# Projection, recurrent mixing, compression and sample dilated attention in one program

## The diff under test

Projection and mixer, and compression and dilated attention, are built into one block; the end of the first stage (wait for all stores, clears, barriers) is gone from between them, and all five groups of semaphores are cleared at the end of the block (`stage.close()`). The compression's programs are woven into the projection's by shifted keys (`tail`, `later`): the first weights' split on VectorE, the turn of unit 0, its high and low parts and the turn of the position rows come before the end of the projection; unit 1 is turned first thing behind it. The gathers of units 0 to 2 and the load of the first weights get earlier keys; the gather of unit 3 waits for the mixer's last normalization, that of unit 4 for the last product of the projection. The buffers are laid out so that what is used early overlaps with nothing that the projection still needs, with waits where it does. The six query transposes of the dilated attention move from ahead of the first product to behind it.

```diff
--- before.py
+++ after.py
-        yield start_of(5) + 18
+        yield start_of(5) + 14
...
-        yield start_of(5) + 19
+        yield start_of(5) + 16.5
...
+            if e in (0, 4):
+                c(dve.tensor_tensor(o, o, d, ALU.mult))
+                dve.sem_inc(self.free, 1)
+                dve.sem_inc(self.normed, 1)
+            else:
+                dve.tensor_tensor(o, o, d, ALU.mult).then_inc(self.free, 1)
...
-                proj.finish(sp)
-                sp.wait_ge(m["prompt_state_out"], 16)
...
+END = start_of(5) + 34
+
+
+def tail(x):
+
+    return start_of(5) + x - END
+
+
+def later(program):
+
+    for x in program:
+        yield x + END
...
+        self.pH = ps("pH", [P, 2, 512])
+        even = ps("pK0", [P, 512])
         self.pT = ps("pT", [P, 4, 512])
-        self.pH = ps("pH", [P, 2, 512])
-        self.pK = ps("pK", [P, 2, 512])
+        self.pK = (even, ps("pK1", [P, 512]))
...
+    def early_sync(self, sp):
+        a = self.a
+        yield tail(15)
+        self.mix.retired(sp)
+        self.proj.turned_stored(sp)
+        sp.dma_start(self.w2[:, :, :], a["phi_w2"][0].rearrange("v h d -> h v d")).then_inc(self.loaded, 16)
...
-        pool.wait_ge(self.idx, 1)
+        yield tail(21)
         for w, (s, c) in enumerate(self.work):
             if w < 3:
                 continue
-            if w >= self.NR:
+            if w == 3:
+                pool.wait_ge(self.mix.normed, 2)
+            elif w == 4:
+                yield 0
+                pool.wait_ge(self.proj.done, 2 * len(self.proj.tiles))
+            elif w >= self.NR:
                 pool.wait_ge(self.turned, self.read(w - self.NR))
-            gather_pages(pool, a, self.m["idx"], self.R(w), self.got[w % self.NR], s, c)
+            gather_pages(pool, a, self.m["pageidx"], self.R(w), self.got[w % self.NR], s, c)
...
-        yield -1
+        yield tail(21.2)
+        pe.wait_ge(self.mix.lvk, 4 * (NL - 1))
+        self.mix.retired(pe)
         turn(0)
-        yield -0.5
+        yield tail(22.2)
         pe.wait_ge(m["w1_in"], 32)
-        pe.transpose(pK[:, 0, 256:288], m["first_pe"][:, :], m["ident"][0:32, 0:32]).then_inc(self.pet, 1)
+        pe.wait_ge(self.proj.kept, self.proj.turn_mark(len(self.proj.tiles)))
+        pe.transpose(pK[0][:, 256:288], m["first_pe"][:, :], m["ident"][0:32, 0:32]).then_inc(self.pet, 1)
         for w in range(len(self.work)):
-            yield w
+            yield w if w else 0.05
...
+            if w < 2:
+                pe.wait_ge(self.proj.evac, 2 * len(self.proj.tiles) - 1 + w)
             hidden(w)
...
+            else:
+                act.wait_ge(self.mix.normed, w + 1)
...
-        yield -0.9
+        yield tail(21.4)
...
-        yield -2.9
+        yield tail(18.2)
         weights(0)
-        yield -0.8
+        yield tail(21.6)
+        dve.wait_ge(m["prompt_state_out"], 16)
         for x in self.keep_at(0):
             low(*x)
-        yield -0.45
+        yield tail(22.6)
...
+                yield 0.3
+                dve.wait_ge(self.proj.done, 2 * len(self.proj.tiles))
+                dve.tensor_copy(m["idx"][:, :, :], m["pageidx"][:, :, :]).then_inc(self.idx, 1)
                 yield 1.0
                 weights(1)
...
+    def early_sync(self, sp):
+        a, proj = self.a, self.cmp.proj
+        yield tail(15.5)
+        sp.dma_start(self.bias[:, :, :, :], a["c_dbias"]).then_inc(self.loaded, 16)
+        sp.wait_ge(self.cmp.mix.sample.back, 16)
+        proj.rows_stored(sp, max(n for n, x in enumerate(proj.tiles) if TILE0["qc"] <= x[1] < TILE0["qc"] + 6))
+        t = TILE0["qc"] * P
+        sp.dma_start(self.qf, a["PT"][t:t + 768, SEQ:NT].rearrange("(n p) t -> p n t", p=P)).then_inc(self.fl, 16)
...
-        yield 0.17
+        yield 0.25
         pe.wait_ge(self.fl, 16)
+        pe.wait_ge(cmp.proj.evac, 2 * len(cmp.proj.tiles))
+        pe.wait_ge(cmp.mix.free, cmp.mix.uses)
...
-        yield -0.4
+        yield 0.2
+        cmp.proj.rows_stored(dve, len(cmp.proj.tiles))
...
+def mix_and_compress(nc, a, m, proj, mix, cmp, dil):
+
+
+    with nc.Block() as block:
+
+        @block.sync
+        def _(sp):
+            weave(proj.sync(sp), mix.sync(sp), mix.early_sync(sp), later(cmp.early_sync(sp)), later(dil.early_sync(sp)))
+            proj.rows_stored(sp, len(proj.tiles))
+            cmp.sync(sp)
+            dil.sync(sp)
+
+        @block.gpsimd
+        def _(pool):
+            weave(mix.pool(pool), shift_caches(pool, proj, a, m["copied"]), mix.early_pool(pool), later(cmp.pool(pool)))
+
+        @block.tensor
+        def _(pe):
+            weave(proj.tensor(pe), mix.prepare_tensor(pe), mix.chunk_tensor(pe), mix.state_tensor(pe), mix.norm_tensor(pe),
+                  later(cmp.tensor(pe)), later(dil.tensor(pe)))
+
+        @block.scalar
+        def _(act):
+            weave(proj.scalar(act), mix.prepare_scalar(act), mix.chunk_scalar(act), mix.state_scalar(act), mix.norm_scalar(act),
+                  later(cmp.scalar(act)), later(dil.scalar(act)))
+
+        @block.vector
+        def _(dve):
+            weave(proj.vector(dve), mix.prepare_vector(dve), mix.chunk_vector(dve), mix.state_vector(dve), mix.norm_vector(dve),
+                  mix.sample.vector(dve, PROLOGUE + 8, 9.8), mix.early_vector(dve),
+                  later(cmp.vector(dve)), later(dil.vector(dve)), later(dil.join(dve)))
...
+                conditioning(nc, a, m)
+                proj = Projection(nc, a, m, stage, first)
+                mix = Mixer(nc, a, m, stage, first, proj)
+                mix.sample = SampleRecurrence(nc, a, m, mix.ot, sem_maker(nc, stage, "rws"), sb_maker(nc, first, "rws"))
...
+                with ExitStack() as space:
+                    cmp = Compression(nc, a, m, stage, space, mix)
+                    dil = Dilated(nc, a, m, stage, space, cmp)
+                mix_and_compress(nc, a, m, proj, mix, cmp, dil)
+                stage.close()
```

More of the change, by code:

```diff
@@ L316, with __init__ @@
     UNSTORED = ("kvc", "vc")
-    def __init__(self, nc, a, m, ctx):
-        sem, sb, ps = (f(nc, ctx, "inp") for f in (sem_maker, sb_maker, ps_maker))
+    def __init__(self, nc, a, m, ctx, space):
+        sem, sb, ps = sem_maker(nc, ctx, "inp"), sb_maker(nc, space, "inp"), ps_maker(nc, space, "inp")
         self.nc, self.a, self.m = nc, a, m
@@ L398, in emit, with rows_stored, turned_stored @@
                          self.pbs[DT:NS + 1:DT, f % 2, :]).then_inc(self.sstored[f % 2], 16)
-    def finish(self, sp):
+    def rows_stored(self, eng, last):
         for s in range(3):
-            sp.wait_ge(self.stored[s], 16 * len([n for n in self.stored_tiles if n % 3 == s]))
+            eng.wait_ge(self.stored[s], 16 * len([n for n in self.stored_tiles if n % 3 == s and n <= last]))
+    def turned_stored(self, sp):
         for s in range(2):
@@ L606, with __init__ @@
 class Mixer:
-    def __init__(self, nc, a, m, ctx, proj):
-        sem, sb, ps = (f(nc, ctx, "rw") for f in (sem_maker, sb_maker, ps_maker))
+    def __init__(self, nc, a, m, ctx, space, proj):
+        sem, sb, ps = sem_maker(nc, ctx, "rw"), sb_maker(nc, space, "rw"), ps_maker(nc, space, "rw")
         self.nc, self.a, self.m, self.proj = nc, a, m, proj
@@ L1208, in norm_vector @@
             dve.wait_ge(self.gated, i + 1)
-            dve.tensor_tensor(o, o, d, ALU.mult).then_inc(self.free, 1)
+            if e in (0, 4):
[4 more added lines that the diff above has]
+                dve.tensor_tensor(o, o, d, ALU.mult).then_inc(self.free, 1)
 class SampleRecurrence:
@@ L1327, with __init__ @@
     NX = 256 + SEQ // 16
-    def __init__(self, nc, a, m, ctx):
-        sem, sb, ps = (f(nc, ctx, "cmp") for f in (sem_maker, sb_maker, ps_maker))
+    def __init__(self, nc, a, m, ctx, space, mix):
+        sem, sb, ps = sem_maker(nc, ctx, "cmp"), sb_maker(nc, space, "cmp"), ps_maker(nc, space, "cmp")
+        self.mix, self.proj = mix, mix.proj
         self.nc, self.a, self.m = nc, a, m
@@ L1339, in __init__ @@
             n += 2 * self.nhalf(s)
-        self.w1h, self.w1l = sb("w1h", [P, 2, 16, P], F32R), sb("w1l", [P, 2, 16, P], F32R)
+        second_h, second_l = sb("w1h1", [P, 16, P], F32R), sb("w1l1", [P, 16, P], F32R)
+        low = sb_maker(nc, space, "sdi")
+        self.side_new = low("new", [P, 3, 2, DT, HD])
+        self.side_q = low("q", [P, 3, DT, HD])
+        self.side_bias, self.side_s = low("bias", [P, 3, DT, 36]), low("s", [P, 3, DT, 36])
+        self.side_o = low("o", [P, 3, DT, HD])
+        self.side_four = low("four", [DT, NS + P])
         self.w2 = sb("w2", [P, 2, HD])
@@ L1354, in __init__ @@
         self.RTh, self.RTl = sb("RTh", [P, 2, 8, self.NX + 1], F32R), sb("RTl", [P, 2, 8, self.NX + 1], F32R)
+        self.w1h, self.w1l = (sb("w1h0", [P, 16, P], F32R), second_h), (sb("w1l0", [P, 16, P], F32R), second_l)
+        self.pH = ps("pH", [P, 2, 512])
+        even = ps("pK0", [P, 512])
         self.pT = ps("pT", [P, 4, 512])
-        self.pH = ps("pH", [P, 2, 512])
```

(91 more changed lines are left out.)

## What the kernel has to compute

```python
def trunk_layer(x, c, lp, past):
    ...
    h = x * (1.0 + sc_m) + sh_m
    q_a, kvc, kvs, kvw, g_a, p_b, q_c, k_c, v_c, g_mrg = _split(h @ lp['w_in'], IN_SPLITS)
    ...
        kvc_full = jnp.concatenate([paged_rows(past['nsa_cmp'], past['page_table']), kvc], axis=3)
    ...
    kc = compress_rows(kvc_full[:, 0], lp['phi_w1'][0], lp['phi_pe'][0], lp['phi_w2'][0])
    vc = compress_rows(kvc_full[:, 1], lp['phi_w1'][1], lp['phi_pe'][1], lp['phi_w2'][1])
    o_cmp, o_slc = nsa_cmp_slc(q_a, pos0, kc, vc, n_slc, gather_fn, slopes_a)
    ...
    o_b, new['rwkv'], new['rwkv_shift'] = rwkv7_mix(p_b, shift0, S0, lp)
    ...
        o_g, lse_g = dilated_attend(q_c[:, :, hs], kv_full, n_pref, win, dil, slopes_c[gidx])
    ...

def compress_rows(rows, w1, pe, w2):
    B, G, L, dk = rows.shape
    hid = lax.conv_general_dilated(rows.reshape(B * G, L, dk), w1, (CMP_STRIDE,), 'VALID',
                                   dimension_numbers=('NWC', 'WIO', 'NWC'))
    hid = jax.nn.gelu(hid + jnp.einsum('ld,ldh->h', pe, w1))
    return (hid @ w2).reshape(B, G, -1, dk)
```

## The kernel as it stood

| what | value |
|---|---|
| time, median of 3 runs | 1854.48 us (1852.68 to 1856.24) |
| profiled execution, first to last instruction (its only recorded time) | 1845.2 us |
| mean granted TensorE clock | 0.962 |
| TensorE busy | 1700.8 us (92%) |
| VectorE busy | 1100.8 us (60%) |
| ScalarE busy | 569.3 us (31%) |
| stretch 640 to 664 us (projection): TensorE busy, DMA | 23.86 of 24.00 us, 332 GB/s |
| stretch 675.2 to 682 us: TensorE busy, granted clock | 2.24 of 6.80 us, 0.71 |
| stretch 682 to 689.2 us: TensorE busy, granted clock | 5.86 of 7.20 us, 0.56 |
| stretch 689.2 to 704 us: TensorE busy, granted clock | 14.80 of 14.80 us, 1.00 |

### Profiler output for the unedited kernel

The page is one execution under the profiler, slowest core; times in us unless marked ns, Lnnn a source line. Parts: engine busy times, 40 slices in busy tenths (PEclk is TensorE's granted clock), DMA queues, the critical chain, the costliest instruction groups (busy, mean ns, idle before and its releaser), DMA issues. The chain is left out here.

```text
span 1845.2 us, 38751 instructions
## 1 busy us (share of the span) xinstructions
PE 1700.8 (92%) x16137; PEld 1491.4 (81%) x16137; DVE 1100.8 (60%) x1943; ACT 569.3 (31%) x1218; POOL 374.0 (20%) x477
## 2 busy tenths in 40 slices
PE   4999899998999988999988998787999999999997
PEld 1998889887999988999884555565987999998776
DVE  3214677777676346889965654563775544443456
ACT  1335433432322222443426755133634100000000
POOL 0000920000001332222124770444000000000600
PEclk8999999999999989999998999798999999999999
DMA  7446785463546886566457560787771233234231
GB/s 270 136 131 196 177 261 170 137 183 104 180 151 208 286 278 219 185 195 212 150 137 278 212 185 1 244 282 239 219 212 66 87 92 92 81 92 141 80 111 63
DMA packets 241283, 311.11 MB, mean 169 GB/s; under 512 B 41557, under 2 KB 192493, under 8 KB 235222
## 3 DMA queue, kind: packets, MB, share of 16 engines
q1 hardware_dynamic: 211862, 176.72, 31.2%
q0 software_dynamic: 29248, 131.93, 21.9%
HBM read 281.19 MB, written 79.61 MB: 196 GB/s over the span
## 5 line engine op out<-in xcount | busy, mean ns | idle before, releaser
L307 PE MATMUL inp_acc<-hh,inp_wh 128*128 128x272 f32 (+1 forms) x1072 | 335.4, 313 | 17.7 <-DVE inp_wl L279 14.6
L307 PE MATMUL inp_acc<-hl,inp_wh 128*128 128x272 f32 (+1 forms) x1072 | 311.9, 291 | 0.0
L307 PE MATMUL inp_acc<-hh,inp_wl 128*128 128x272 f32 (+1 forms) x1072 | 311.7, 291 | 0.0
L307 PEld LDWEIGHTS inp_acc<-hh,inp_wh 128*128 128x128 f32 (+1 forms) x1072 | 203.3, 190 | 32.6 <-DVE inp_wl L279 15.2
L307 PEld LDWEIGHTS inp_acc<-hl,inp_wh 128*128 128x128 f32 (+1 forms) x1072 | 203.9, 190 | 3.4 <-issue 3.1
L307 PEld LDWEIGHTS inp_acc<-hh,inp_wl 128*128 128x128 f32 (+1 forms) x1072 | 203.2, 190 | 0.4
L274 DVE CAST trk_wh<-trk_w 128x1024 fp32r<-128x1024 f32 x62 | 46.2, 745 | 179.8 <-PE trk_pz L288 124.2
L1444 PE MATMUL cmp_pH<-cmp_RTh,cmp_w1h 128*128 128x256 f32 (+3 forms) x512 | 149.8, 293 | 0.0
L279 DVE TENSOR_TENSOR inp_wl<-inp_w,inp_wh 128x1024 fp32r<-128x1024 f32 x64 | 77.4, 1209 | 120.4 <-ACT inp_wh L461 119.2
L1444 PE MATMUL cmp_pH<-cmp_RTl,cmp_w1h 128*128 128x256 f32 (+3 forms) x512 | 147.0, 287 | 0.0
L1444 PE MATMUL cmp_pH<-cmp_RTh,cmp_w1l 128*128 128x256 f32 (+3 forms) x512 | 146.8, 287 | 0.0
(11 more groups left out here) (602 smaller groups left out, 3745.3 us busy)
## 6 DMA issues: line engine op xcount, KB each, us to landing
trk_w<-in_w_ffn_dram SPq DMA_DIRECT2D x66, 512.0 KB, 3.9
out_dram<-in_cache_dil_dram POOLq DMA_DIRECT2D x64, 511.0 KB, 5.8
inp_w<-in_w_in_dram SPq DMA_DIRECT2D x63, 512.0 KB, 7.1
sdi_kv<-in_cache_dil_dram SPq DMA_DIRECT2D x288, 64.0 KB
ringA<-in_w_ada_dram SPq DMA_DIRECT2D x16, 1024.0 KB, 8.1
PT<-inp_o SPq DMA_DIRECT2D x58, 272.0 KB, 4.5
ada_wada<-in_w_ada_dram SPq DMA_DIRECT2D x8, 1024.0 KB, 11.3
out_dram<-in_cache_dil_dram POOLq DMA_DIRECT2D x16, 508.0 KB, 8.4
```

What stands on the lines that cost most here:

```text
L307: i = pe.matmul(out, l, r, start=(first and n == 0), stop=(last and n == 2))
```

## On the chip

The kernel needs nearly the same time, 0.3% more.

| | before | with the change |
|---|---|---|
| time, median of 20 runs each | 1852.74 us | 1857.29 us |
| lowest to highest | 1845.79 to 1859.49 us | 1848.15 to 1864.85 us |
| ratio, 95% interval | | 1.003 (1.0016 to 1.0045): slower, by 0.3% |
| profiled execution: its time, first to last instruction | span 1845.2 us | 1848.15 us, span 1846.1 us |

The kernel became slower by 4.55 us in the medians; by the ratio's interval 3.0 to 8.3 us. Single runs scatter over 14 to 17 us, and the profiled execution with the change is the quickest of its 20, so the two spans say little; stretches of the traces, counted from a common point, say more.

What follows compares the result with a forecast made beforehand. TensorE was taken to set the time on both sides of the 14.2 us seam between projection and compression. Gains and costs summed as 8.3 + 3 - 2.5 - 1 = 7.8 us, giving 1846.5 us, range 1841 to 1852.

Steps and rivals of the forecast that it cites:

- The seam gives 8.3 us: Between projection and first compression product: 14.2 us, less 4.1 us of TensorE work ahead and 1.8 us behind, gains 8.3 us.
- Late weights or gathers hold up the last projection tiles, 1 us: End of the projection: VectorE's weight split or a late gather may hold up the last tiles, costing 1 us.
- the way to the other side: Inside the projection: late pages or weights stall TensorE and VectorE, eating 8 us, clears still paid; about 1858 us, slower 0.06.
- The dilated attention's wait for new rows shrinks by 3 us: Behind the compression's start: loads start some 11 us earlier, TensorE comes 8 us earlier, so about 3 us of wait goes.
- The moved clears give back 2.5 us: End of compression: three clears with barriers move there instead of vanishing, costing 2.5 us; two cost at most 3.6 us.

Runs made afterwards that it cites:

- the second profile: Profile from running the changed kernel once more, unaltered, beside the kernel before: median 1857.52 us against 1852.70, ratio 1.0043 (1.0017 to 1.007).

## Looking back

### Why the prediction was wrong

The forecast was 1846.5 us, some 8 us faster (its own sum, 7.8 us off 1854.48, gives 1846.7); the kernel became 4.55 us slower in the medians, 1857.29 against 1852.74 us. **The main cause: with the early compression work woven into the projection's last tiles, VectorE and then TensorE stand for the first compression weights and the position rows loaded with them, which land too late for that place while the DMA engines are full.** In two profiles VectorE stood 9.9 and 11.8 us ahead of the weights' cast, and TensorE, which needs VectorE's next result for a projection tile, 5.4 and 7.7 us.

Times are counted here from a point common to all kernels, the start of the second evacuation of the 64th of 67 projection tiles. In the kernel before the same two loads had landed 8.6 us after that point and cost nothing, as VectorE came to the weights only 15.8 us later, behind the barriers. With the change they were issued 4.6 to 7.1 us earlier, but landed 7.9 and 10.2 us after the point in the two profiles, and VectorE, with projection work behind it in its program, asked for them 2.0 and 1.6 us ahead of it. With the last 14 cache copies left out and nothing else altered the loads landed 3.2 us ahead of the point and those waits vanished. The DMA share from 640 to 664 us fell from 0.99 to 0.82 (to 0.58 in the same stretch as counted from the point), the projection ended 7.6 to 10 us earlier, and the kernel took 1848.44 us against 1851.78 of the kernel before beside it.

Point by point:

- *The seam gives 8.3 us* (two turns at full clock stay; query transposes and a wait for their scaling move behind the first product). Right in mechanism and size where nothing is held up: without the 14 copies the first product came 23.1 us after the common point, 33.6 in the kernel before. That is 10.5 us, or 8.8 after the 0.6 us of transposes and the 1.1 us wait behind it.
- *Late weights or gathers hold up the last projection tiles, 1 us.* This is the step that failed most: the wait was foreseen, its size was not. The projection grew by 9.7 and 12.1 us in the two profiles of the changed kernel; 2.1 us of that is the moved-in turns of unit 0 and the position rows (19.5 to 21.6 us without the copies), so the hold-up was 7.6 and 10.0 us. Part of it is the clock: after TensorE had stood 5.4 us the granted clock was 0.50 (1.2 GHz) from 668 to 672 us. I had named this as the way to the other side, at about 1858 us, and given all slower outcomes a chance of only 0.06, though the trace before already had the DMA engines moving 332 GB/s from 640 to 664 us, at a share of 0.99, and the two loads landing 8.6 us behind the common point.
- *The dilated attention's wait for new rows shrinks by 3 us, since its loads start 11 us earlier.* Wrong in sign. I derived the start from the arrival of unit 3's pages, but in the merged program the sync queue first waits for the projection's last stores, so the loads move with the projection's end. In the two profiles of the changed kernel they began 2.4 and 0.0 us earlier than before, counted from the common point. Without the copies they began 3.3 us after the last evacuation had started (684.67 to 688.01 us), 10 us earlier than before; but the first product had come 10.5 us earlier too, and the 16 cache loads ahead of the new rows took 14.4 us to issue instead of 10.75. VectorE's wait was 11.8 us before, 12.4 to 14.3 us in all merged kernels; TensorE's longest wait behind it was 7.1 us before, 7.7 to 9.6 us in them.
- *The moved clears give back 2.5 us.* TensorE's wait at the end of the stage went from 3.6 to 5.1 us: 1.5 us. Right in kind, too large by 1 us.

From the first product to the next stage the changed kernel takes 295.8 us in both profiles, 290.3 before. Of these 5.5 us the traces show 1.5 (clears), 1.7 (transposes and their wait), and for the longer wait behind the new rows 2.4 in the second profile, which makes up the whole. In the first that wait grew by only 0.8 us, and a stretch at low clock from 698 to 702 us took the rest as far as I can tell, 36 matmuls before and 24 with the change. The first line is the kernel before, the second the changed one; the clock is the last column but two:

```profile
698.00:702.00 4.00, 4.00 (x36) 4.00 (x35) 3.90 (x5) 1.41 (x3) 2.88 (x2) 1.00 0.86 311
```

```profile
698.00:702.00 4.00, 4.00 (x24) 4.00 (x23) 3.85 (x4) 1.78 (x4) 1.90 (x2) 0.61 1.04 413
```

That low stretch is in this one profile only: the other merged kernels' traces have the same pauses around the query scaling and full clock behind them (37 matmuls from 698 to 702 us in the second profile). So it is no steady price of the merge, and no run isolated it. With the 14 copies left out, where the projection was undisturbed, only 3.3 us of the 10.5 were left at the next stage: of the 7.2 us lost, 1.5 are the clears, 1.7 the transposes and their wait, 2.5 the longer wait behind the new rows (9.6 us), and 1.5 stay open.

The cause has no single engine. With VectorE's split alone put behind the last projection split, the last tile's own weights came late and ScalarE, then TensorE (7.3 us), stood for them; the time was 1856.6 us. With the last tile's weights loaded first, and the split where the change has it, TensorE stood 13.4 us: 1861.4 us. With both, TensorE stood 4.3 us for the position rows within the last tile: 1855.3 us. With the position rows' turn behind the last tile as well, no engine met the late transfer ahead of projection work, apart from 1.4 us of TensorE for an evacuation; the next stage began 6.1 us earlier than without that third edit, counted from the common point, and the kernel took 1848.7 us against 1851.8, a ratio of 0.9988 (0.9963 to 1.0014) that is not told apart from 1. So the merge as such is not shown to be a loss; where its waits stand made it one.

The Trainium skill, page "DMA: Bandwidth & Descriptors", section "Rules for kernel authors", advises to issue a DMA early, compute, and wait on its semaphore late. The runs agree for the third part: issued early and waited for early the weights cost TensorE 5.4 to 7.7 us inside the projection, waited for behind the last tile none there. Another section of the Trainium skill's page "DMA: Bandwidth & Descriptors", "Issuing engines are not separate DMA queues", says that transfers started by different engines run on the same 16 DMA engines and interleave; the run without the 14 copies agrees, since copies started by GpSimd held up loads started by the sync engine (6.5 us from the position rows' issue to their landing, against 15.8 and 18.7).

What stays open: how much of the hold-up comes from the bandwidth and how much from the sync queue's slow issue, since leaving out copies took away both; how much of VectorE's wait is for the position rows alone, which its split does not read, but which share a semaphore with the weights and landed last; what leaving out the 14 copies gives the kernel before, whose TensorE was busy for 23.86 of the 24 us from 640 to 664 us; and whether the merged kernel can be made reliably faster than the kernel before with all copies made.

### What to carry to other kernels

Before weaving the next stage's first work into the end of a stage, ask for each engine what stands behind the new wait in its program: a transfer that landed unnoticed, long before it was used, becomes a stall of the busy engine once an instruction that needs it is put ahead of that engine's, or its supplier's, remaining work. Read the DMA share of that stretch and the landing of the transfer first. At a share of 0.99 an earlier issue did not buy an earlier landing: issued 5 to 7 us earlier, the loads landed 0.7 us earlier in one profile and 1.6 us later in the other. Take the slowest landing, and put every wait for such a load behind the last piece of the old stage. Removing a barrier only pays for what its followers were really waiting for: here the dilated attention's loads, which followed pages gathered behind the barrier, then followed the projection's last stores.

### What the hardware showed unexpectedly

The issue of a 16 KB load of position rows held the sync queue for 5.9 to 15.2 us when it came right behind the 1 MB load of the compression weights (512 bytes a row) under a full DMA load, and 2.64 us with 14 copies fewer; what stood behind it on that queue, stores of results and in the changed kernel the last projection weights, was issued only after it.
